# Two borders of the mixers and two stretches of a two-layer float32 model: the work of ScalarE and VectorE in another order

## What was changed

The edit reorders work; the matmuls, the number of weight halves and of `ada_w` pieces stay as they are.

- in_b: the pieces of `rope_query` move: block 0 to steps 3 to 6, block 1 to steps 8, 9 and 10, block 2 to step 11 and, between the low halves, step 0. `ADA_STEPS` gives set 0 eleven pieces, sets 1 to 3 four each, the gate set nine. `take_ada` follows each eighth piece.
- in_b to out_b: gate 3 is taken and applied in step 15 of the gate set; its heads are turned after unit 1 of out_b. The reload of `res` follows at step 0.
- out_b to in_v and out_g to dkv: the last unit is done tile by tile (`by_tile`); VectorE adds and weighs tile by tile, ScalarE takes the root of tile 0 for itself (`tile_rms`), TensorE turns by tile (`turn_by_tile`). The low weights of the next stage's second unit move behind the first groups (in_v) or behind the rows (dkv), and the first chunk of the first group is released for itself (`chunk_hi`, `chunk_lo`). In dkv the squares of the blocks before stand earlier on ScalarE, the weights of each further unit stand before its two groups of `xa`, and the last product of `ada_w` moves behind two of them.
- in_q to uq: the rope key is turned after unit 1 and copied after one weight unit; a root without use follows `take_gates`; the first queries are turned inside the first unit of `z_uq`, after its third chunk.

```diff
-ADA_STEPS = [{0: 1, 1: 1, 2: 1, 3: 1, 5: 1, 7: 1, 8: 1, 11: 1}] + 3 * [{1: 2, 2: 1, 3: 1, 8: 1, 10: 1, 11: 2}] + [{}]
+ADA_STEPS = [{0: 1, 1: 2, 2: 1, 3: 1, 4: 1, 5: 1, 6: 1, 7: 2, 10: 1}] + 3 * [{1: 2, 7: 1, 10: 1}] + \
+    [{1: 1, 3: 1, 7: 1, 10: 2, 11: 1, 12: 1, 14: 2}]
...
-                if first_group is not None and c % 2 == 0 and t == 0:
+                if first and c == 0 and t == 0:
+                    pe.wait_ge(chunk_lo, first)
+                elif first_group is not None and (c % 2 == 0 or first and c == 1) and t == 0:
...
-    product("out_b", 0, xb, before=await_heads, then=lambda q: turn_heads(3) if q == 0 else None)
+    product("out_b", 0, xb, before=await_heads, then=lambda q: turn_heads(3) if q == 1 else None)
...
+        product("out_b", b, xb, qs=range(3) if b == 3 else None,
+                then=lambda q: turn_sum(2 * b - 2 + q) if q < 2 else None)
+    product("out_b", 3, xb, qs=(3,), n0=15, by_tile=True)
+    def turn_by_tile(g0, src, at, ready, values):
+        for i in range(2):
+            await_turn_bank(g0 + i)
+        for t in range(NT):
+            pe.wait_ge(ready, values[t])
+            for i in range(2):
+                for cc in range(2):
+                    cols = src[:, t, at + (2 * i + cc) * P:at + (2 * i + cc + 1) * P]
+                    last = pe.transpose(turn_bank[(g0 + i) % 2][:, cc * S + t * P:cc * S + (t + 1) * P], cols, ident)
+                if t:
+                    last.then_inc(turned, 1)
+    b0 = BLOCK0["out_b"] + 3
+    turn_by_tile(TURN0["xg"] + 6, res, 3 * NB, bank_free[b0 % 2], (read_out(b0) - 1, read_out(b0)))
+    bank = use(SMALL0["xg"])
+    for t in range(NT):
+        pe.wait_ge(factor_ready, t + 1)
+        last = pe.matmul(bank[:, t * P:(t + 1) * P], ones, small[:, t * P:(t + 1) * P], start=True, stop=True)
+    last.then_inc(small_done, 1)
...
+            if last:
+                product("out_g", 7, X, qs=(3,), n0=4 * 7 + 3, by_tile=True)
...
-    pe.wait_ge(rows_begun, 1)
-    for g in range(2):
-        turn(TURN0["xq"] + g, tiles(side, 2 * P * g))
+    turn_by_tile(TURN0["xq"], side, 0, rows_begun, (1, 2))
     pe.wait_ge(xn_ready, 1)
...
-        elif q == 2:
+        elif q == 1:
             pe.wait_ge(xn_ready, 3)
             turn(TURN0["kr"], [(t * P, small[:, 384 + t * RD:384 + (t + 1) * RD]) for t in range(NT)])
+        elif q == 2:
             pe.wait_ge(xn_ready, 4)
...
-    turn_queries(g0, 1, 0)
...
+    def first_queries(q, cc):
+        if q == 0 and cc == 2:
+            turn_queries(g0, 1, 0)
+            for g in (TURN0["kr"], g0 - 2, g0 - 1):
+                pe.wait_ge(turn_free[g % 2], g // 2 + 2)
...
+                    mid=first_queries if before is None else None,
...
-        if j == 4 and q in (4, 8, 12):
-            take_gate(q // 4 - 1)
+        if j == 4 and q in (4, 8, 12, 15):
+            take_gate(3 if q == 15 else q // 4 - 1)
...
         if q == 0:
-            take_gate(3)
-        elif q == 1:
-            split_heads(3)
             act.wait_ge(gated, 4)
             act.dma_start(res[:], held).then_inc(reloaded, 16)
...
+        if q == 1:
+            split_heads(3)
...
-        last = act.activation(stat[:, 2 + t:3 + t], stat[:, 68 + t:69 + t], ACT.Sqrt, scale=1.0 / D,
-                              bias=stat[:, 66 + t:67 + t])
-    last.then_inc(rms_ready, 1)
+        act.activation(stat[:, 2 + t:3 + t], stat[:, 68 + t:69 + t], ACT.Sqrt, scale=1.0 / D,
+                       bias=stat[:, 66 + t:67 + t]).then_inc(rms_ready if t else tile_rms, 1)
+        if t == 0:
+            hi_half(UNIT0["in_v"] + 1, 0)
...
+            if c == 0:
+                last.then_inc(chunk_hi, 1)
         last.then_inc(hi_turned, 1)
+        if g == 1:
+            hi_half(UNIT0["in_v"] + 1, 1)
...
+            for q in range(3 if half and b == 3 else 4):
+                split_hi(n0 + 2 + q)
+                if half == 1 and b and q == 1:
+                    act.wait_ge(res_ready, 4 + b)
+                    for t in range(NT):
+                        steps.did(act.activation(ubuf[:, t, :], res[:, t, (b - 1) * NB:b * NB], ACT.Square,
+                                                 accum_out=block_sums[:, t, b - 1:b]))
...
+        split_hi(n0 + q)
         for i in range(2):
             late_modulated(2 * q + i)
-        split_hi(n0 + q)
...
-    copy_turned(TURN0["kr"], kr_t, RD, n=S)
+        if q == 0:
+            copy_turned(TURN0["kr"], kr_t, RD, n=S)
...
     take_gates(BLOCK0["in_q"] + 1, UNIT0["in_q"] + 8, 0)
+    steps.did(act.activation(stat[:, 70:71], eps, ACT.Sqrt))
...
     def residual_rows(n_rms):
-        dve.wait_ge(rms_ready, n_rms)
-        steps.did(dve.reciprocal(stat[:, 4:6], stat[:, 2:4]))
-        steps.wait()
-        for cols, done in ((slice(0, NB), rows_begun), (slice(NB, D), xn_ready)):
-            for t in range(NT):
-                last = dve.tensor_scalar(side[:, t, cols], res[:, t, cols], stat[:, 4 + t:5 + t], None, ALU.mult)
-                if t == 0:
-                    steps.did(last)
-            last.then_inc(done, 1)
+        for t in range(NT):
+            dve.wait_ge(rms_ready if t else tile_rms, n_rms if t else 2)
+            steps.did(dve.reciprocal(stat[:, 4 + t:5 + t], stat[:, 2 + t:3 + t]))
+            steps.wait()
+            dve.tensor_scalar(side[:, t, 0:NB], res[:, t, 0:NB], stat[:, 4 + t:5 + t], None, ALU.mult)\
+                .then_inc(rows_begun, 1)
+        steps.did(dve.tensor_scalar(side[:, 0, NB:], res[:, 0, NB:], stat[:, 4:5], None, ALU.mult))
+        dve.tensor_scalar(side[:, 1, NB:], res[:, 1, NB:], stat[:, 5:6], None, ALU.mult).then_inc(xn_ready, 1)
+        split_lo(UNIT0["dkv"] + 1)
...
         for q in range(3):
             split_lo(n0 + 2 + q)
             add_ada(m0 + q)
-        lo_half(n0 + 5, 0)
-        dve.wait_ge(half_used, 2 * (n0 + 4))
         dve.wait_ge(res_ready, 7)
         for t in range(NT):
+            dve.wait_ge(half_used if t else tile_done, 2 * (n0 + 4) if t else 2)
             dve.tensor_tensor(rbuf[:, t, :], banks[2 * (b0 % 2) + t][:], rows[:, 3 * NB:], ALU.mult)\
                 .then_inc(bank_free[b0 % 2], 1)
-        for t in range(NT):
             dve.wait_ge(bank_free[b0 % 2], read_out(b0) - 1 + t)
             dve.tensor_tensor(res[:, t, 3 * NB:], res[:, t, 3 * NB:], rbuf[:, t, :], ALU.add)\
                 .then_inc(res_ready if t else last_added, 1)
-        lo_half(n0 + 5, 1)
     def add_out(half, b):
...
         if j and q == 0:
-            rope_query(j - 1, 2, ((0, 0), (0, S)))
+            rope_query(j - 1, 2, ((0, S),))
         lo_half(n, 0)
+        if j and q == 0:
+            rope_query(j - 1, 2, ((1, 0),))
         for part, h in now:
...
         lo_half(n, 1)
         if j and q == 0:
-            rope_query(j - 1, 2, ((1, 0), (1, S)))
-        if j < 4 and 4 <= q < 8:
-            rope_query(j, 0, ((q // 2 - 2, q % 2 * S),))
-        if j < 4 and q in (9, 10):
-            rope_query(j, 1, ((q - 9, 0), (q - 9, S)))
+            rope_query(j - 1, 2, ((1, S),))
+        if j < 4 and 3 <= q < 7:
+            rope_query(j, 0, ((q // 5, (q + 1) % 2 * S),))
+        if j < 4 and 8 <= q < 11:
+            rope_query(j, 1, ((0, 0),) if q == 8 else ((0, S), (1, 0)) if q == 9 else ((1, S),))
+        if j < 4 and q == 11:
+            rope_query(j, 2, ((0, 0),))
...
+        if j == 4 and q == 15:
+            apply_gate(3)
         for i in range(ADA_STEPS[j].get(q, 0)):
             add_ada(m + i)
+            if (m + i) % 8 == 7:
+                take_ada((m + i) // 8)
...
-        if q == 1:
-            split_heads(3)
         if q != 15:
             split_lo(n0 + 2 + q)
+            if q == 1:
+                split_heads(3)
             add_ada(m0 + q)
-        if q == 0:
-            apply_gate(3)
         if q == 7:
             take_ada(ADA0["out_b"])
         if q % 4 == 3:
             if q == 3:
                 dve.wait_ge(reloaded, 16)
-            dve.wait_ge(half_used, 2 * (n0 + q + 1))
-            add_block("out_b", q // 4)
-            weigh_block(q // 4)
-    split_lo(n0 + 2 + 15)
-    dve.wait_ge(rms_ready, 3)
-    steps.did(dve.reciprocal(stat[:, 4:6], stat[:, 2:4]))
-    steps.wait()
+            for t in range(NT):
+                if q == 15 and t == 0:
+                    dve.wait_ge(tile_done, 1)
+                else:
+                    dve.wait_ge(half_used, 2 * (n0 + q + 1))
+                add_tile(q // 4, t)
+                weigh_tile(q // 4, t)
     for t in range(NT):
-        last = dve.tensor_scalar(small[:, t * P:(t + 1) * P], ident, stat[:, 4 + t:5 + t], None, ALU.mult)
-    last.then_inc(factor_ready, 1)
+        dve.wait_ge(rms_ready if t else tile_rms, 3 if t else 1)
+        steps.did(dve.reciprocal(stat[:, 4 + t:5 + t], stat[:, 2 + t:3 + t]))
+        steps.wait()
+        dve.tensor_scalar(small[:, t * P:(t + 1) * P], ident, stat[:, 4 + t:5 + t], None, ALU.mult)\
+            .then_inc(factor_ready, 1)
...
```

(25 more changed lines are left out.)

69 lines of the change are left out of this document (30 added, 39 removed).

## What the kernel has to compute

```python
q_all = proj[..., :3 * 2048].reshape(b, s, 3, 16, 128)   # in_b
gate = proj[..., 3 * 2048:]
x = x + (merged * jax.nn.silu(gate)) @ w_out_b           # out_b
return rmsnorm(x, norm_f)
```

```python
h = rms_norm(x, norm_g[i]) * (1.0 + scale) + shift
x = x + gate * gmlp_mixer(h, ...)                        # in_v, in_uz, out_g
c_kv, k_r = jnp.split(h_kv @ w_dkv, [512], axis=-1)      # dkv
c_q, z = jnp.split(h @ w_in, [512], axis=-1)             # in_q
q = (rms_norm(c_q, g_qa) @ w_uq)                         # uq
x = x + gate * ((o * jax.nn.silu(z)) @ w_out)            # out_q
```

## Baseline

| | |
|---|---|
| median of 3 runs | 2178.58 us (2178.52 to 2178.64) |
| the profiled execution | 2178.7 us |
| its span in the trace | 2177.0 us |
| PE busy | 2103.1 us, 97% |
| DVE, ACT busy | 1572.5 us (72%), 1091.8 us (50%) |
| mean granted clock of TensorE | 0.988 |
| moved from HBM | 517.36 MB, 240 GB/s over the span |

### One profiled run, no edit

How to read it: one execution, slowest core, us unless ns; L and a number is a source line. 1 busy time by engine, 2 the same in 40 slices (tenths; PEclk the granted TensorE clock), 3 DMA queues, 4 the chain that set the end, 5 groups by cost and what they waited for, 6 DMA issues and landing times.

```text
span 2177.0 us, 28718 instructions
## 1 busy us (share of the span) xinstructions
PE 2103.1 (97%) x9718; PEld 1744.1 (80%) x9718; DVE 1572.5 (72%) x2482; ACT 1091.8 (50%) x1693; POOL 13.7 (1%) x29
## 2 busy tenths in 40 slices
PE   7999999999999989999899999999999989999999
PEld 6888888888877777878688888888888878778877
DVE  5766777787778777757777778787787767556655
ACT  5444554444434334645644454454444456767752
POOL 0000000000000000000000000000000000000000
...
GB/s 284 304 280 255 239 272 319 307 280 280 198 152 222 170 195 156 155 215 286 225 306 290 279 310 282 302 290 282 290 298 288 285 203 192 186 149 136 135 141 169
DMA packets 94542, 522.86 MB, mean 240 GB/s; under 512 B 10416, under 2 KB 10704, under 8 KB 49136
## 3 DMA queue, kind: packets, MB, share of 16 engines
...
HBM read 517.36 MB, written 4.21 MB: 240 GB/s over the span
## 4 chain that ended last, share of the span: by engine, by line
PE 88%; DVE 5%; ACT 4%; issue 2%; DMA 1%; ACTq 0%; SPq 0%; DVEq 0%
PE bank L489 80%; PE bank L511 2%; DVE w_lo L1487 2%; PE bank L631 2%; ACT w_hi L891 1%; DMA raw<-units 1%; PE bank L724 1%; DVE ada_raw L1506 1%; PE bank L534 0%; PE bank L823 0%; DVE rbuf L1597 0%; PE bank L821 0%; DVE rbuf L1610 0%; PE bank L568 0%; PE bank L543 0%
## 5 line engine op out<-in xcount | busy, mean ns | idle before, releaser
L891 ACT ACTIVATE w_hi<-raw 128x1024 fp32r<-128x1024 f32 (+2 forms) x702 | 725.1, 1047 | 859.3 <-PE bank L489 601.4
L1487 DVE TENSOR_TENSOR w_lo<-raw,w_hi 128x1024 fp32r<-128x1024 f32 (+2 forms) x702 | 834.9, 1206 | 373.0 <-ACT w_hi L891 370.5
L489 PE MATMUL bank<-w_hi,xa_hi 128*128 128x512 f32 x1952 | 777.6, 398 | 22.8 <-DVE ubuf L1601 18.3
L489 PE MATMUL bank<-w_hi,xa_lo 128*128 128x512 f32 x1952 | 765.9, 392 | 0.0
L489 PE MATMUL bank<-w_lo,xa_hi 128*128 128x512 f32 x1952 | 765.6, 392 | 0.0
L489 PEld LDWEIGHTS bank<-w_hi,xa_hi 128*128 128x128 f32 x1952 | 370.6, 190 | 101.8 <-DVE ubuf L1601 19.3
L489 PEld LDWEIGHTS bank<-w_hi,xa_lo 128*128 128x128 f32 x1952 | 369.7, 189 | 78.6
L489 PEld LDWEIGHTS bank<-w_lo,xa_hi 128*128 128x128 f32 x1952 | 370.6, 190 | 75.1
L489 PE MATMUL bank<-w_hi,xb_hi 128*128 128x512 f32 (+2 forms) x864 | 333.3, 386 | 2.5 <-DVE w_lo L1487 2.2
L489 PE MATMUL bank<-w_hi,xb_lo 128*128 128x512 f32 (+2 forms) x864 | 328.4, 380 | 0.0
L489 PE MATMUL bank<-w_lo,xb_hi 128*128 128x512 f32 (+2 forms) x864 | 328.3, 380 | 0.0
(11 more groups left out here) (246 smaller groups left out, 1244.5 us busy)
## 6 DMA issues: line engine op xcount, KB each, us to landing
...
ada_raw<-ada_units SPq DMA_DIRECT2D x256, 512.0 KB, 5.5
...
```

The source lines that it names most:

```text
L489: last = pe.matmul(ps[t][:, 0:cols], l, r, start=c == 0 and k == 0, stop=c == CPU * units_of - 1 and k == 2)
L891: act.activation(half_of(w_hi, n0, i), half_of(raw, n0, i), ACT.Copy).then_inc(hi_done, 1)
L1487: dve.tensor_tensor(half_of(w_lo, n0, i), half_of(raw, n0, i), half_of(w_hi, n0, i), ALU.subtract)\
```

## A guess before measuring

The prediction took TensorE, busy 97%, as the bound, its idle time mostly waits for VectorE. Parts A1 to G plus 2.1 us of wait tails summed to 58.9 us off 2178.7: 2119.8 us (chance 0.72), range 2111 to 2136 us.

## On the chip

| | before | changed |
|---|---|---|
| median | 2178.55 us (4 runs, 2176.56 to 2178.64) | 2119.32 us (4 runs, 2116.05 to 2120.75) |
| the profiled execution, span | 2178.7, 2177.0 us | 2118.4, 2116.7 us |
| PE busy | 2103.1 us, 97% | 2088.0 us, 99% |
| mean granted clock | 0.988 | 0.997 |

What follows compares the result with a forecast made beforehand.

Steps and rivals of the forecast that it cites:

- A1: in_b, block 0's rotary pieces one step earlier: four waits at unit 8 and their slow units go, 27.5 us.
- A2: in_b, pieces of blocks 1 and 2 earlier, fewer modulation products in sets 1 to 3: turn waits go, 9.1 us.
- B: Border in_b to out_b, heads turned behind unit 1: a 4.8 us wait and a slow unit go, 6.8 us.
- C: Border out_b to in_v, last unit tile by tile: factor 2.4 us earlier, VectorE's list still the bound, 2.1 us gained.
- D: Border out_g to dkv: first matmul 3.6 us earlier, a 2 us wait ends, units 5 and 6 wait, 4.9 us gained.
- E: Key's turn one unit earlier, its copy no longer behind a weight half: the 1.3 us wait goes, 1.3 us.
- F: Dummy root after the gates loads ScalarE's table early: a 0.9 us wait nearly goes, 0.7 us.
- G: First queries turned inside the first z unit: first scores 5.5 us earlier, second queries wait about 1.0, 4.4 us gained.
- Rival 1: in_b: a VectorE piece comes 3 us late, each set keeps 2.3 us wait plus 1.4 slow unit; 2134.6 us, chance 0.15.
- Rival 2: Mixer borders give 8 us more if TensorE runs as VectorE's chain begins; 2111.8 us, chance 0.07.
- Rival 3: in_b: the release at unit 8 follows TensorE's own progress, so 27.5 us is not gained; 2147.3 us, chance 0.03.
- Rival 4: in_b: VectorE a unit early at 12 waits (steps 3, 8, 11), TensorE lacks weights, 65.5 us lost; 2185.3 us, chance 0.03.

Runs made afterwards that it cites:

- experiments 1 to 3: Kernel before with all in_b edits, 2140.67 us; with only the rotary pieces' new order, 2148.13 us; with only the new ADA_STEPS table (and take_ada), 2171.28 us.
- experiment 4: Kernel before with unused TensorE matmuls (14 in set 0, 22 in sets 1 to 3) ahead of the wait of unit 8: 2167.0 us.
- part A alone: Kernel before with only the in_b edits (rotary pieces earlier, new ADA_STEPS, take_ada behind each eighth piece): 2140.67 us, ratio 0.982.
- experiment 7: Changed kernel with out_b's blocks 0 to 2 added before weighing, and second queries made before VectorE waits for the first head's exponentials: 2125.35 us.
- experiment 6: Changed kernel with in_v's second-unit weights ahead of the roots and no dummy root, 2119.24 us; with old dkv order and first queries before the z unit, 2125.79 us.

## Looking back

### Why the prediction was right

**A1, right.** Rows 5's reading (the release stands in step 7 behind the head's output, one step earlier it would be early enough) is what experiments 1 to 3 show, to 0.1 us. The cost of the slow units was taken from the chain and came to 9.2 us; the comparison in the table gives 8.3 and experiment 4 gives 8.2. The measured 27.5 also has the tails of its four waits in it, with which the forecast was 28.1, so the even match is in part luck. The slack of 1.0 us was 0.7: I counted to the end of the last small product's record (624.61), and the next matmul begins 0.25 us before such an end (in the changed kernel 618.73, against 618.59 + 0.39).

**A2, right, size low** (9.1 and its tails; 10.6). The turns of block 1 (0.57 in each of sets 1 to 3) were no term of the sum; they are three of the six waits that make up the 7.7 us. The slack of 0.8 is 1.26 in the trace: the last piece ends at 656.32, TensorE turns at 657.58.

**B, right with an omission.** The border gave 7.6 for 6.8 us, of which 1.0 in unit 1 comes already with part A alone. But the same diff adds and weighs tile by tile in all four blocks of out_b, and I costed that only for the last. In the other three it puts a weighing (0.69 us) ahead of the addition that TensorE's turn waits for: 1.4 us lost, which experiment 7 gives back.

**C, wrong step, right size.** The first matmul comes 3.4 us earlier against "about 3", and 0.5 is lost again in a slower first unit, which is within what that unit varies. The step that failed is the bound: VectorE's list from the first scaled group to group 6, "all of it busy", and group 6 "late by 1.3". Group 6 is met late, but by 0.17 us and in both kernels alike: the second and third unit of in_v last 5.44 and 5.61 us before (1065.21, 1070.65, 1076.27) and the same after. The list stands for 0.68 us in the changed kernel, for a weight half that TensorE's own first unit releases (experiment 6), so it moves forward with TensorE. I took VectorE's busy share of the stretch (11.53 of 13.00 us) for a bound without asking what each half waits for. The gain is the start's gain, 2.9.

**D, right sum of two wrong terms.** The start gave 3.9 (3.6 forecast), less 0.5 of clock; the wait of 2 us went (1.94 with what follows it). Units 5 and 6 (counted from 0) begin 3.42 and 3.46 us behind the units ahead of them, 3.37 and 3.46 before, so they don't wait half a microsecond each, and in_q's unit, which was to come 1.3 us sooner relative to the start, has its wait as before and 0.15 more. These two errors cancel.

**E, F, right.** F also decides the price of a table load. The load lasts 1.28 us and the next activation begins 0.01 us behind it, in the changed kernel as in the earlier trace rows:

```profile
1819.20 1.28 ACT L1404 ACT_TABLE_LOAD   x1
1820.49 0.20 ACT L1404 ACTIVATE stat<-tab 128x1 f32<-128x1 f32 x1
```

and taking the dummy away costs 0.90 us. The Trainium skill, ScalarE: Activation LUTs, section What ACT_TABLE_LOAD costs, would have 2.66 us for a load with its drain; this trace does not show the drain, behind the load or in front of it, where the activation before ends at 1819.18.

**G, right.** The wait for the second queries is 0.7 us where 1.0 was forecast, and the chain is the one described: experiment 7 shows that making the queries first does not shorten it.

**The rivals.** Rival 1 (VectorE slips) had the slack nearly right and did not happen; its price was too high. Rival 2 (the borders give 8 us more) would have needed the clock, too: filling the waits gives back 4.0 us there, 2.7 of them net. Rival 3 fell with experiments 1 to 3. Rival 4, a full unit early at 12 waits, found nothing to decide: no wait of TensorE for weights appears in in_b.
